# Weight slabs of eight blocks in place of sixteen in a five-mixer network on one core

## The chip, the core and the metric

The kernel runs on one core of a Trainium2 chip. The core has a matrix engine (TensorE, PE in the rows, with its weight loads as PEld), a vector engine (VectorE, DVE), an activation engine (ScalarE, ACT), a general engine (GpSimd, POOL) and an engine that here only issues transfers (SyncE, SP). Each runs its own list of instructions in order and waits for the others by semaphores. The metric is the device time of one execution in microseconds (us), the median of several runs.

## What is computed

A sequence of 512 tokens with 1024 features goes through a first block with three branches (a state space scan named SSD, a gated linear recurrence, an attention over a memory of 256 tokens), and then through four more layers, in this order: a diagonal state space mixer (s5), a sliding window attention (swa), a latent attention (mla) and a spatial gating unit (sgu). Cut to its frame:

```python
def first_block(x, mem, ...):
    h = rms_norm(x, norm_g[l])
    z, xbc, dt_raw, lru_gate, lru_x, q, gate_logits = jnp.split(h @ w_in[l], SPLIT_POINTS, axis=-1)
    xbc = jax.nn.silu(causal_dwconv(xbc, ssd_conv_w[l], ssd_conv_b[l]))
    y = ssd_scan(xs, dt, ...) + xs * ssd_d[l][:, None]
    y_ssd = rms_norm(y * jax.nn.silu(z), ssd_norm_g[l])
    y_lru = rg_lru(causal_dwconv(lru_x, ...), ...) * jax.nn.silu(lru_gate)
    y_mem = memory_attention(q, rms_norm(mem, mem_norm_g[l]), w_kv[l])
    merged = gates[0] * (y_ssd @ w_br_ssd[l]) + gates[1] * (y_lru @ w_br_lru[l]) + gates[2] * (y_mem @ w_br_mem[l])
    return rms_norm(x + merged @ w_out[l], final_g)

def second_block(x, ...):
    for branch in (s5_branch, swa_branch, mla_branch, sgu_branch):
        x = x + rmsnorm(branch(rmsnorm(x, pre_norm), ...), post_norm)
    return x
```

Each branch is a product with a large input weight, a mixer, a gate `silu(z)` and a product with an output weight. All of it is in float32.

## The kernel before

**Weights.** All weights stand in HBM as one list of 128x128 blocks in the order of their use, cut into slabs of SLAB blocks (128 partitions x SLAB*128 columns). SP loads slab after slab into the ring, a buffer of RING slabs (line 438, `ring<-slabs`); before the load of slab s it waits until slab s - RING has been used up. TensorE multiplies float32 values as two rounded parts: the weight's high part times the high and the low part of the input, and the weight's low part times the input's high part. So each slab is split: ScalarE copies it, rounded, into `ring_high` (`make_high`, line 443, a buffer of AHEAD slabs), and then VectorE subtracts this from the slab, into `ring_low` (`make_low`, line 448; GpSimd does the subtraction at some places of swa and mla). A block is then three matmuls in a row, at lines 486, 487 and 488. A few slabs are plain: they are used unsplit at line 485.

**Tiles.** An output tile is 128 features x 512 tokens in one PSUM bank. For an inner size of 1024 it takes eight blocks, 24 matmuls. So a slab of 16 blocks is two such tiles.

**What sets the order.** Each stage is a function with one program for each engine, written out by hand. A use (a tile's bank, or a point within a stage) that holds the last block of slab s is noted in `end_slab` as the one after which slab s + AHEAD is split. In the programs of ScalarE and VectorE, `split_high` and `split_low` stand at each tile: they do the split that hangs on this tile, and nothing where none does. `split_high` waits until slab s - AHEAD has been used, then for the load of s. `make_low` waits for the copy. `wait_slab` has TensorE wait for the subtraction before the first block of a slab.

**The places that the prediction speaks of.** `stage_xbc` is the start: the first slab is copied and subtracted there in four pieces of 512 columns (lines 883 and 788), so that TensorE can begin with the first; then come the norm of the input and 24 tiles, which VectorE convolves (lines 668 and 670). `stage_ssd` has four groups g with four tiles z(g, j) each. For each j VectorE forms exponents (line 1088, eight instructions), ScalarE takes their exponential (`decays`, line 1157, two instructions), and VectorE multiplies by a mask (line 1118) and adds up an output (lines 1042 to 1053). ScalarE's `silu_z` stands behind `decays`, and it begins with `split_high`. On VectorE `split_low` stands behind the exponents. In the s5 layer's glu stage ScalarE has the split, the sigmoid of a glu tile (line 2977) and the gated product's high part (line 3028) for each tile, and VectorE the low part (line 3032), for which the next product waits.

## Time and profile before

| | us |
|---|---|
| median of 3 runs | 2144.12 (2143.81 to 2145.57) |
| the profiled execution | 2148.43 |
| its span, first to last instruction | 2146.3 |
| TensorE busy | 1979.9 (92%) |
| VectorE busy | 1337.9 (62%) |
| ScalarE busy | 862.5 (40%) |
| GpSimd busy | 466.7 (22%) |

| stretch, us | length | PE busy | DVE busy | ACT busy | what runs |
|---|---|---|---|---|---|
| 0 to 185 | 185 | 156.0 | 156.5 | 68.7 | start, norm, xbc |
| 185 to 341 | 156 | 136.5 | 136.8 | 99.1 | SSD |
| 341 to 1060 | 719 | 700.9 | 375.9 | 259.1 | gates, recurrence, memory, output |
| 1060 to 1330 | 270 | 244.2 | 148.5 | 98.6 | s5 |
| 1330 to 1700 | 370 | 344.5 | 244.6 | 154.4 | swa, start of mla |
| 1700 to 2020 | 320 | 299.6 | 195.3 | 148.9 | mla, start of sgu |
| 2020 to 2146 | 126 | 98.2 | 80.2 | 33.8 | sgu, end |

Busy times are of one execution. Where the busy time of an engine nearly fills a stretch, that engine sets the pace there; where several have gaps, their waits for one another do. The mean granted clock of TensorE is 0.972.

### The profile page before, as it was taken

What the parts mean: (1) busy time and instruction counts of PE and PEld (TensorE: products, weight loads), DVE (VectorE), ACT (ScalarE), POOL (GpSimd) and SP (SyncE); (2) the same over time, 40 slices, a digit from 0 to 9 for tenths busy, and PEclk for the clock granted to TensorE, in tenths of its full rate; (3) what the DMA queues carried; (4) which work ended last, traced back from release to release, by engine and by line L of the source; (5) the groups of instructions that cost most, each with busy time, mean ns of one, the idle gap of its engine ahead of it and who ended that gap; (6) DMA issues with size and microseconds to landing.
All of it is one profiled execution on the core that took longest, in us unless ns stands there. A gap on an engine that the chain in (4) does not pass through costs nothing.

```text
span 2146.3 us, 24904 instructions
## 1 busy us (share of the span) xinstructions
PE 1979.9 (92%) x9910; PEld 1556.6 (73%) x9910; DVE 1337.9 (62%) x1935; ACT 862.5 (40%) x1248; POOL 466.7 (22%) x393
## 2 busy tenths in 40 slices
PE   7798898999999999999999899988999999899986
PEld 5686776778567888768887676866777766578865
DVE  7997985636549236555557454677378477737474
ACT  5324566312278224422232343355352354434332
POOL 0574110535059403033300101011002010100001
PEclk9999999999999999999999999999999999999998
DMA  3234431234222434433556526211122210123211
GB/s 145 84 140 156 131 126 49 87 139 162 89 98 98 157 118 157 157 108 129 175 153 153 137 80 125 79 59 41 59 103 80 97 40 20 40 79 129 97 60 59
DMA packets 63890, 225.20 MB, mean 105 GB/s; under 512 B 14288, under 2 KB 31360, under 8 KB 43424
## 3 DMA queue, kind: packets, MB, share of 16 engines
q1 hardware_dynamic: 22896, 162.54, 21.9%
q0 software_dynamic: 19760, 45.83, 7.2%
q10 hardware_dynamic: 21120, 15.26, 3.2%
q8 instruction: 78, 1.28, 0.2%
q14 instruction: 36, 0.29, 0.0%
HBM read 208.72 MB, written 14.81 MB: 104 GB/s over the span
## 4 chain that ended last, share of the span: by engine, by line
PE 63%; DVE 11%; ACT 5%; issue 3%; ACTq 1%; DMA 1%; POOL 0%; DVEq 0%; POOLq 0%
PE bank L486 18%; PE bank L487 18%; PE bank L488 18%; PE bank L485 2%; DVE ring_low L448 2%; ACT ring_high L443 2%; PE bank L3421 1%; PE bank L3452 1%; ACTq L2596 1%; ACT swa_s L3313 1%; PE bank L621 1%; DVE lru_x L2028 1%; PE bank L2114 1%; DVE swa_s L3231 1%; PE bank L3437 1%
## 5 line engine op out<-in xcount | busy, mean ns | idle before, releaser
L486 PE MATMUL bank<-h_high,ring_high 128*128 128x512 f32 x1248 | 505.5, 405 | 47.0 <-DVE ring_low L448 13.9
L448 DVE TENSOR_TENSOR ring_low<-ring,ring_high 128x2048 fp32r<-128x2048 f32 x135 | 328.3, 2432 | 316.9 <-ACT ring_high L443 316.5
L487 PE MATMUL bank<-h_low,ring_high 128*128 128x512 f32 x1248 | 491.7, 394 | 0.0
L488 PE MATMUL bank<-h_high,ring_low 128*128 128x512 f32 x1248 | 491.3, 394 | 0.0
L443 ACT ACTIVATE ring_high<-ring 128x2048 fp32r<-128x2048 f32 x144 | 275.3, 1912 | 431.4 <-PE bank L488 424.5
L486 PEld LDWEIGHTS bank<-h_high,ring_high 128*128 128x128 f32 x1248 | 238.2, 191 | 113.9 <-issue 52.4
L487 PEld LDWEIGHTS bank<-h_low,ring_high 128*128 128x128 f32 x1248 | 238.4, 191 | 52.7 <-issue 4.6
L488 PEld LDWEIGHTS bank<-h_high,ring_low 128*128 128x128 f32 x1248 | 237.7, 190 | 51.0
L448 POOL TENSOR_TENSOR ring_low<-ring,ring_high 128x2048 fp32r<-128x2048 f32 x9 | 44.4, 4929 | 375.1 <-ACT ring_high L443 375.1
L486 PE MATMUL bank<-gated_high,ring_high 128*128 128x512 f32 x256 | 104.1, 407 | 8.3 <-DVE sq L3717 5.0
L487 PE MATMUL bank<-gated_low,ring_high 128*128 128x512 f32 x256 | 102.2, 399 | 0.0
L488 PE MATMUL bank<-gated_high,ring_low 128*128 128x512 f32 x256 | 101.8, 398 | 0.0
L486 PEld LDWEIGHTS bank<-gated_high,ring_high 128*128 128x128 f32 x256 | 49.1, 192 | 22.3 <-issue 7.5
L486 PE MATMUL bank<-ring_high,h_high 128*128 128x512 f32 (+1 forms) x160 | 60.5, 378 | 3.5 <-ACT u_tok L2730 2.1
L1307 ACT ACTIVATE sq<-bank 128x512 f32<-128x512 f32 x32 | 19.3, 603 | 104.5 <-PE bank L488 104.5
L487 PE MATMUL bank<-ring_low,h_high 128*128 128x512 f32 (+1 forms) x160 | 59.6, 373 | 0.0
L488 PE MATMUL bank<-ring_high,h_low 128*128 128x512 f32 (+1 forms) x160 | 59.6, 372 | 0.0
L3563 ACT ACTIVATE mla_s<-mla_s,mla_st 128x128 f32<-128x128 f32 (+1 forms) x64 | 36.0, 563 | 58.3 <-DVE mla_st L3475 56.1
L487 PEld LDWEIGHTS bank<-gated_low,ring_high 128*128 128x128 f32 x256 | 48.9, 191 | 11.8 <-issue 1.0
L488 PEld LDWEIGHTS bank<-gated_high,ring_low 128*128 128x128 f32 x256 | 48.9, 191 | 11.4
L485 PE MATMUL bank<-lru_x,ring 128*128 128x512 f32 x112 | 50.0, 609 | 3.6 <-DVE lru_x L1903 3.6
L486 PE MATMUL bank<-xs_high,ring_high 128*128 128x512 f32 x128 | 50.9, 397 | 1.1 <-DVE ring_low L448 1.1
(528 smaller groups left out, 3857.7 us busy)
## 6 DMA issues: line engine op xcount, KB each, us to landing
ring<-slabs SPq DMA_DIRECT2D x149, 1024.0 KB, 4.8
acs_rows<-acs_rows POOLq DMA_DIRECT2D x16, 512.0 KB, 4.6
s_outputs<-s_ca POOLq DMA_DIRECT2D x4, 1152.0 KB, 5.6
x<-xT SPq DMA_DIRECT2D x2, 2048.0 KB, 8.3
exp_acs<-acs_rows POOLq DMA_DIRECT2D x16, 256.0 KB, 8.8
s_b<-s_br POOLq DMA_DIRECT2D x8, 512.0 KB, 4.4
s_rows<-s_powers POOLq DMA_DIRECT2D x16, 256.0 KB, 6.6
s_inputs<-s_w POOLq DMA_DIRECT2D x8, 512.0 KB, 3.0
```

The costliest lines, as they stand in the source:

```text
L443: act.activation(self.ring_high[:, self.splits_before[s] % AHEAD, :], self.ring[:, s % RING, :], ACT.Copy)\
L448: dve.tensor_tensor(self.ring_low[:, s % RING, :], self.ring[:, s % RING, :], self.ring_high[:, self.splits_before[s] % AHEAD, :].bitcast( ...
L485: return pe.matmul(out, w, x, start=start, stop=stop)
L486: pe.matmul(out, w[0], x[0], start=start, stop=False)
L487: pe.matmul(out, w[0], x[1], start=False, stop=False)
L488: return pe.matmul(out, w[1], x[0], start=False, stop=stop)
L621: pe.matmul(C.bank[u.b][:, 0:n], C.ones[:], C.sq[:, i % 4, 0:n], start=(k == 0), stop=(k == len(grp) - 1)).then_inc(summed.sem, 1)
L2028: dve.tensor_tensor_scan(L.XL[:, m, :], L.R[:, m, :], q, 0.0, ALU.mult, ALU.add)\
L2114: mm = pe.matmul(C.bank[u.b][:], L.V[:, mt, a:a + P], L.PT[:, mt, :], start=(mt == 0), stop=(mt == 1))
L2596: act.dma_start(self.L.TZ[b % 2][16 * m:16 * m + 16, :, :], rows[:, :, 16 * m:16 * m + P])\
L3231: ins = dve.scalar_tensor_tensor(out=L.S[:, j % 2, n, e, lo:256], in0=C.bank[u.b][:, n % 2 * 256 + lo:n % 2 * 256 + 256], scalar=C.st[:, 1 ...
L3563: ins = act.activation(s, s, ACT.Exp, bias=st[:, 0, i:i + 1], accum_out=st[:, 1, i:i + 1])
```

## The change

The slab is halved, to eight blocks, and the ring and the ring of high parts hold twice as many: six slabs and four. The buffers are of the same size in bytes. A tile of eight blocks is now a slab. So a split of 128x1024 hangs on each such tile, where one of 128x2048 hung on every second, and the load of a slab is one of 512 KB. The tile that is split after tile t is t + 4, and the one loaded is t + 6. The rest of the diff fits the start stage to it: the four pieces are now halves of two slabs, each with its own load, and the points in the stage at which slabs end are three.

```diff
-SLAB = 16
-RING = 3
-AHEAD = 2
+SLAB = 8
+RING = 6
+AHEAD = 4
...
-    piece_high, piece_low, row_used = C.reserve("piece_high", 4), C.reserve("piece_low", 4), C.reserve("row_used", 6)
-    row_at = {0: 0, 1: 1, 2: 2, 3: 3, 4: 3, 5: 4, 6: 5}
-    piece = lambda k: slice(k * 4 * P, (k + 1) * 4 * P)
+    piece_high, piece_low, row_used = C.reserve("piece_high", 4), C.reserve("piece_low", 4), C.reserve("row_used", 4)
+    row_at = {0: 0, 1: 1, 2: 1, 3: 2, 4: 2, 5: 3, 6: 3}
+    piece = lambda k: (k // 2, slice(k % 2 * 4 * P, (k % 2 + 1) * 4 * P))
...
                 if k < 4:
                     dve.wait_ge(piece_high.sem, piece_high.at(k))
-                    dve.tensor_tensor(C.ring_low[:, 0, piece(k)], C.ring[:, 0, piece(k)], C.ring_high[:, 0, piece(k)].bitcast(F32),
+                    s, cols = piece(k)
+                    dve.tensor_tensor(C.ring_low[:, s, cols], C.ring[:, s, cols], C.ring_high[:, s, cols].bitcast(F32),
                                       ALU.subtract).then_inc(piece_low.sem, 1)
-                if k == 3:
-                    dve.wait_ge(piece_low.sem, piece_low.at(3))
+                if k in (1, 3):
+                    dve.wait_ge(piece_low.sem, piece_low.at(k))
                     dve.sem_inc(C.low_made, 1)
-            C.make_low(dve, 1)
+            C.make_low(dve, 2)
+            C.make_low(dve, 3)
...
-            for _, use in ends:
+            for _, use in ends[:2]:
                 C.split_low(dve, use)
...
             norm.done(dve, KD - 1)
+            C.split_low(dve, ends[2][1])
             C.split_low(dve, us[-1])
...
                 if k < 4:
-                    if k == 0:
-                        act.wait_ge(C.slab_loaded[0], 16)
-                    act.activation(C.ring_high[:, 0, piece(k)], C.ring[:, 0, piece(k)], ACT.Copy).then_inc(piece_high.sem, 1)
-                if k == 3:
-                    act.wait_ge(piece_high.sem, piece_high.at(3))
+                    s, cols = piece(k)
+                    if k in (0, 2):
+                        act.wait_ge(C.slab_loaded[s], 16)
+                    act.activation(C.ring_high[:, s, cols], C.ring[:, s, cols], ACT.Copy).then_inc(piece_high.sem, 1)
+                if k in (1, 3):
+                    act.wait_ge(piece_high.sem, piece_high.at(k))
                     act.sem_inc(C.high_made, 1)
-            C.make_high(act, 1)
+            C.make_high(act, 2)
+            C.make_high(act, 3)
```

VectorE in the SSD stage before, from the split that hangs on z(1, 0) to the mask product at j = 3 (the names are those of the kernel with a buffer's number; line 1088 is the exponents, 1118 the mask product, 448 the subtraction):

```order
L448 TENSOR_TENSOR ring_low_53<-ring_52,ring_high_54 128x2048
...
L1118 TENSOR_TENSOR decay_80<-decay_80,cb_masked_79 128x512 x2
L1088 TENSOR_SCALAR decay_80<-acs_rows_37_85,acs_tok_88 128x128 x8
L1118 TENSOR_TENSOR decay_80<-decay_80,cb_masked_79 128x512 x2
...
L1088 TENSOR_SCALAR decay_80<-acs_rows_36_84,acs_tok_88 128x128 x8
L448 TENSOR_TENSOR ring_low_53<-ring_52,ring_high_54 128x2048
L1118 TENSOR_TENSOR decay_80<-decay_80,cb_masked_79 128x512 x2
...
L1088 TENSOR_SCALAR decay_80<-acs_rows_37_85,acs_tok_88 128x128 x8
L1118 TENSOR_TENSOR decay_80<-decay_80,cb_masked_79 128x512 x2
```

The same place now (line numbers of the changed kernel are six higher here: 1094 is the exponents, 1124 the mask product):

```order
L448 TENSOR_TENSOR ring_low_53<-ring_52,ring_high_54 128x1024
...
L1124 TENSOR_TENSOR decay_80<-decay_80,cb_masked_79 128x512 x2
L1094 TENSOR_SCALAR decay_80<-acs_rows_37_85,acs_tok_88 128x128 x8
L448 TENSOR_TENSOR ring_low_53<-ring_52,ring_high_54 128x1024
L1124 TENSOR_TENSOR decay_80<-decay_80,cb_masked_79 128x512 x2
...
L1094 TENSOR_SCALAR decay_80<-acs_rows_36_84,acs_tok_88 128x128 x8
L448 TENSOR_TENSOR ring_low_53<-ring_52,ring_high_54 128x1024
L1124 TENSOR_TENSOR decay_80<-decay_80,cb_masked_79 128x512 x2
...
L1094 TENSOR_SCALAR decay_80<-acs_rows_37_85,acs_tok_88 128x128 x8
L448 TENSOR_TENSOR ring_low_53<-ring_52,ring_high_54 128x1024
L1124 TENSOR_TENSOR decay_80<-decay_80,cb_masked_79 128x512 x2
```

The two full subtractions of a group stood at j = 0 and j = 2; four half ones stand at each j now, the two added ones between exponents and mask product.

ScalarE at the end of the s5 glu stage, before (line 2977 is the sigmoid of a glu tile, 3028 the high part of the gated product):

```order
L3028 ACTIVATE gated_high_157<-s_glu_156 128x512
L2977 ACTIVATE s_glu_156<-bank,cols_58 128x512
L3019 ACTIVATE root_57<-z_155 128x512
L3028 ACTIVATE gated_high_157<-s_glu_156 128x512
L443 ACTIVATE ring_high_54<-ring_52 128x2048
L2977 ACTIVATE s_glu_156<-bank,cols_58 128x512
L3028 ACTIVATE gated_high_157<-s_glu_156 128x512 x2
```

And now:

```order
L3034 ACTIVATE gated_high_157<-s_glu_156 128x512
L443 ACTIVATE ring_high_54<-ring_52 128x1024
L2983 ACTIVATE s_glu_156<-bank,cols_58 128x512
L3025 ACTIVATE root_57<-z_155 128x512
L3034 ACTIVATE gated_high_157<-s_glu_156 128x512
L443 ACTIVATE ring_high_54<-ring_52 128x1024
L2983 ACTIVATE s_glu_156<-bank,cols_58 128x512
L3034 ACTIVATE gated_high_157<-s_glu_156 128x512 x2
```

The copy ahead of the last sigmoid is half as long, and another half now stands one tile earlier. On VectorE the subtraction ahead of the last low part is halved in the same way.

## Rows read from the trace of the kernel before

**Rows 1.** Waits of TensorE, whole span: engine, line, releaser: total us, times, longest.
```profile
PE bank L486 <- DVE ring_low L448: 18.2, 10, 9.9
PE bank L486 <- DVE ring_low L788: 12.5, 1, 12.5
...
PE bank L3213 <- ACT swa_pt L3330: 3.1, 1, 3.1
...
PE bank L3421 <- ACT mla_pt L3582: 1.7, 1, 1.7
```
**Rows 2.** Groups: line, engine, out<-in, shape, count | busy us, mean ns | idle before.
```profile
L448 DVE TENSOR_TENSOR ring_low<-ring,ring_high 128x2048 fp32r<-128x2048 f32 x135 | 328.3, 2432 | 316.9 <-ACT ring_high L443 316.5
L443 ACT ACTIVATE ring_high<-ring 128x2048 fp32r<-128x2048 f32 x144 | 275.3, 1912 | 431.4 <-PE bank L488 424.5
...
L788 DVE TENSOR_TENSOR ring_low<-ring,ring_high 128x512 fp32r<-128x512 f32 x4 | 2.7, 685 | 1.5 <-ACT ring_high L883 1.5
L883 ACT ACTIVATE ring_high<-ring 128x512 fp32r<-128x512 f32 x4 | 2.5, 619 | 1.7 <-DMA ring<-slabs 1.7
```
**Rows 3.** Timeline of VectorE, SSD group 1: start, duration, instruction [idle before].
```profile
232.09 2.29 DVE L448 TENSOR_TENSOR ring_low<-ring,ring_high 128x2048 fp32r<-128x2048 f32 x1 [0.30 <-ACT ring_high L443]
...
239.64 1.65 DVE L1088 TENSOR_SCALAR decay<-acs_rows,acs_tok 128x128 f32<-128x128 f32 x8
241.21 1.47 DVE L1118 TENSOR_TENSOR decay<-decay,cb_masked 128x512 f32<-128x512 f32 x2
...
249.26 2.29 DVE L448 TENSOR_TENSOR ring_low<-ring,ring_high 128x2048 fp32r<-128x2048 f32 x1 [2.50 <-ACT ring_high L443]
251.47 1.29 DVE L1118 TENSOR_TENSOR decay<-decay,cb_masked 128x512 f32<-128x512 f32 x2
```
**Rows 4.** Timeline of ScalarE, the same group.
```profile
230.15 1.91 ACT L443 ACTIVATE ring_high<-ring 128x2048 fp32r<-128x2048 f32 x1 [5.82 <-PE bank L488]
...
241.32 0.63 ACT L1157 ACTIVATE decay<-decay 128x512 f32<-128x512 f32 x1 [0.15 <-DVE decay L1088]
...
247.33 1.90 ACT L443 ACTIVATE ring_high<-ring 128x2048 fp32r<-128x2048 f32 x1
```
**Rows 5.** Timelines of the start: ScalarE's first piece, VectorE's split after the norm.
```profile
8.50 0.72 ACT L879 ACTIVATE h_high<-x,cols 128x512 fp32r<-128x512 f32 x1 [3.91 <-DMA cols<-cols]
10.96 0.63 ACT L883 ACTIVATE ring_high<-ring 128x512 fp32r<-128x512 f32 x1 [1.73 <-DMA ring<-slabs]
...
46.43 2.29 DVE L448 TENSOR_TENSOR ring_low<-ring,ring_high 128x2048 fp32r<-128x2048 f32 x1 [1.18 <-ACT ring_high L443]
```
**Rows 6.** Timeline of TensorE in the xbc stage, two of its waits.
```profile
72.52 0.77 PE L486 MATMUL bank<-h_high,ring_high 128*128 128x512 f32 x1 [9.92 <-DVE ring_low L448]
...
174.95 1.97 PE L977 MATMUL bank<-ident,xs 128*128 128x128 f32 x8 [2.41 <-DVE sq L670]
```
**Rows 7.** Timeline of TensorE in the memory stage, one of its waits.
```profile
839.74 0.36 PE L486 MATMUL bank<-mem_high,ring_high 128*128 128x256 f32 x1 [2.48 <-DVE ring_low L448]
```
**Rows 8.** Timelines at stage boundaries: memory attention, s5 glu, swa, mla.
```profile
888.85 2.29 DVE L448 TENSOR_TENSOR ring_low<-ring,ring_high 128x2048 fp32r<-128x2048 f32 x1 [3.68 <-ACT ring_high L443]
...
894.61 0.70 PE L2106 MATMUL bank<-ident,probs 128*128 128x128 f32 x2 [1.32 <-DVE probs L2141]
...
1272.40 1.92 ACT L443 ACTIVATE ring_high<-ring 128x2048 fp32r<-128x2048 f32 x1 [0.67 <-PE bank L488]
...
1280.46 0.51 PE L486 MATMUL bank<-gated_high,ring_high 128*128 128x512 f32 x1 [1.84 <-DVE gated_low L3032]
...
1396.46 2.29 DVE L448 TENSOR_TENSOR ring_low<-ring,ring_high 128x2048 fp32r<-128x2048 f32 x1 [11.66 <-ACT ring_high L443]
...
1709.97 4.58 PE L3421 MATMUL bank<-mla_k,mla_q 128*128 128x128 f32 x16 [1.59 <-ACT mla_k L3553]
```
**Rows 9.** DMA issues (KB each, median us to landing), and ScalarE's one late load.
```profile
ring<-slabs SPq DMA_DIRECT2D x149, 1024.0 KB, 4.8
...
865.32 1.92 ACT L443 ACTIVATE ring_high<-ring 128x2048 fp32r<-128x2048 f32 x1 [4.25 <-DMA ring<-slabs]
```

More of the change, by code:

```diff
@@ L880, in _ @@
                 if k < 4:
-                    if k == 0:
-                        act.wait_ge(C.slab_loaded[0], 16)
-                    act.activation(C.ring_high[:, 0, piece(k)], C.ring[:, 0, piece(k)], ACT.Copy).then_inc(piece_high.sem, 1)
-                if k == 3:
-                    act.wait_ge(piece_high.sem, piece_high.at(3))
+                    s, cols = piece(k)
[4 more added lines that the diff above has]
+                    act.wait_ge(piece_high.sem, piece_high.at(k))
                     act.sem_inc(C.high_made, 1)
-            C.make_high(act, 1)
+            C.make_high(act, 2)
+            C.make_high(act, 3)
             for i in range(KD):
                 norm.square(act, i)
-            for _, use in ends:
+            for _, use in ends[:2]:
                 C.split_high(act, use)
@@ L893, in _ @@
             norm.highs_on_act(act)
+            C.split_high(act, ends[2][1])
             C.split_high(act, us[-1])
```

## The prediction, made before the changed kernel ran

> **What bounds the kernel now.** First the busy shares by stretch: TensorE is busy for 92% of the span, so what can be won lies in its waits, unless its work changes, and it doesn't: the same matmuls run in the same order. In the first two stretches VectorE is as busy as TensorE, and there the two waits of one for the other have to be told apart. So next I read TensorE's waits, summed by line and releaser [rows 1]: the subtraction that makes a weight's low part is waited for ten times, 18.2 us, one of them 9.9, and once 12.5 us at the start. Then the groups that are halved [rows 2], and then the timelines of VectorE and ScalarE at the places where TensorE or VectorE waits for a split [rows 3 to 8]. What to look for there: a wait shown behind an instruction is worth something only if the engine that waits is late for the rest of its stage too.
>
> The profiled execution took 2148.43 us, 2.1 more than its span and 4.3 more than the median of the runs, 2144.12. The sum below is a difference, made against the profiled execution; I take it off the median.
>
> **The price of a half.** On ScalarE a copy of 2048 columns takes 1.91 us and one of 512 columns 0.62 [rows 2]. The straight line through both gives 0.84 ns a column and 0.19 us that don't scale, so 1024 columns take 1.05, and two of them 0.19 more than a whole one. On VectorE a whole subtraction takes 2.29 us where GpSimd is quiet, and the next instruction starts 2.21 after it [rows 3]. A piece of 512 takes 0.69 [rows 2], which puts a half at 1.2 busy and about 1.13 to the next start, 0.07 more a pair (0.15 if nothing overlaps). 144 copies and 135 subtractions so get 27 and 9 to 20 us of work more. Most of it is hidden: ScalarE stands idle 431 us before its copies and VectorE 317 before its subtractions [rows 2].
>
> **The start.** ScalarE starts on the input at 8.50 and on the first weight slab at 10.96, and waits 1.73 for it [rows 5]. The slab so came 2.4 after the input, which stands ahead of it on the same queue; half of it comes some 1.2 earlier (an estimate, from half of that time), and TensorE's first matmul with it: **-1.2** (0 to -1.7). After the norm VectorE waits 1.18 for a copy before its split at 46.43 [rows 5]; with a half it waits 0.3: **-0.9**. From there to 175 VectorE works with hardly a gap. So the wait of 9.92 at 72.52, half of all there is on subtractions, buys nothing: TensorE catches up and waits for the last convolutions at 174.95 again [rows 6]. In this stretch eleven whole subtractions cost 0.07 each more: **+0.7** (to +1.6).
>
> **SSD.** Here the change adds a wait. A group lasts 39 us (the stretch of 156 by four), and VectorE is idle in it only when it waits for a copy: 0.30 before z(g, 0)'s split and 2.50 before z(g, 2)'s [rows 3]. At z(g, 1), where no split hung, it went from the exponents (239.64) straight to the mask product at 241.21 [rows 3]. Now `split_low` stands between. The copy for it is queued on ScalarE behind both exponentials, and the second ends at 241.32 + 0.63 = 241.95 [rows 4]; at z(g, 2) the copy starts so, at 247.33, and the subtraction follows its end at once [rows 3, 4]. So the half copy ends near 242.95, VectorE stands for 1.7 in which it would have worked, and then subtracts for 1.1: 2.8 at z(g, 1), and the same at z(g, 3). Queued behind on VectorE are the mask product and the output sums, for which TensorE and then the next exponents wait. On the other side z(g, 2) waits 0.86 less and subtracts 1.08 less, and z(g, 0) saves 0.30 + 1.08. A group: 2 x 2.8 - 1.94 - 1.38 = +2.3, four of them **+9.1**. The bounds: -4.2, if the added waits were hidden (2 x 1.13 - 3.32 = -1.06 a group), and +14.6, if z(g, 0) saves nothing because TensorE's tile sets its time [rows 4]. I take the middle value, since each of its parts is a row of this stage.
>
> The Trainium skill, page "Perfetto Trace Analysis", section "Optimizing Scalar/DVE Operations", gives an overhead per instruction of some 93 ns on ScalarE and 60 on VectorE, advises larger operations where the engine is saturated, and says that breaking instructions up lets work end sooner where these engines aren't saturated but make others wait. The line through rows 2 gives 0.19 on ScalarE, about the profiled double that the page speaks of. By its overhead alone the two added subtractions of a group cost 0.12 us, SSD 0.5 in place of 9.1, and the sum would be near -15 (an estimate from the page). The page prices the cut, and not the hand-off between two engines that the cut adds.
>
> **Elsewhere.** The other eight waits on subtractions are 18.2 - 9.9 - 1.0 = 7.2 us; the longest is 2.48 at 839.74, where the whole split is queued behind a norm [rows 1, 7]. A half that was split a tile earlier ends 1.9 sooner or more, so all eight should go; where VectorE sets the pace they come back in part, and I take off 1.0: **-6.2** (-3 to -7.2).
>
> At the boundaries a whole copy or subtraction stands right before something for which TensorE waits. Memory attention: the subtraction at 888.85 ends just before the first maximum, and TensorE waits 1.32 for the first probabilities at 894.61 [rows 8]: 0.86 + 1.08 sooner, of which the wait takes **-1.3**. The s5 glu: the copy at 1272.40 stands before the last sigmoid, and a subtraction before the last low part, for which TensorE waits 1.84 at 1280.46 [rows 8]: -0.86 - 1.08 = **-1.9**. swa: the subtraction at 1396.46 waits for its copy and stands before the first logits [rows 8], and the cycle of logits, exponentials and sums that follows sets the pace of the stage: again 0.86 + 1.08, **-2.0**. mla: a copy stands before the first key, for which TensorE waits 1.59 at 1709.97 [rows 8]: **-0.9**. And twice a copy stands before the probabilities' move, waits of 3.1 and 1.7 [rows 1]: **-1.7**. These six give -7.8 together, from 0 (below) to -9.
>
> **Loads.** A slab of 1024 KB lands 4.8 us after its issue, and 149 of them in 2146 us make one every 14.4; half a slab lands in 2.4 to 4.8, and both halves in 9.6 at the worst. The one late load cost ScalarE 4.25 at 865.32 [rows 9]. Since a tile's load is issued six tiles ahead, where it was three slabs, I cost this at nothing.
>
> **Sum.** -1.2 - 0.9 + 0.7 + 9.1 - 6.2 - 7.8 = -6.3 us. From the median: 2144.1 - 6.3 = **2137.8**. A measurement of this kernel can tell about 0.2% from no change, 4.3 us.
>
> **Rivals.** *Slower: the added half takes the saved half's place.* At the boundaries the order of the glu stage shows a half more, one tile earlier, on the same engine. If ScalarE comes to the awaited step no sooner for that, the six boundaries give 0 in place of -7.8; with the other eight waits at half, -3.1, the sum is -1.2 - 0.9 + 0.7 + 9.1 - 3.1 = +4.6, and with SSD between 9.1 and its upper bound some +7: 2151. It decides from where the gains outside SSD fall below 9.1 - 4.3 = 4.8. For it: VectorE and ScalarE hand work to and fro at nearly every tile. Against it: at the boundaries the earlier half falls into waits of ScalarE for TensorE (0.67 before 1272.40, 11.66 on VectorE before 1396.46) [rows 8].
>
> *No change.* SSD costs 9.1 as worked out, the gains at the boundaries are half (-3.9), and the rest stands: -2.4, 2141.7; with the eight waits at half too, +0.7: 2145. Taken as 2144.
>
> *Faster: the hand-offs in SSD are hidden.* If TensorE's own chain in SSD has the slack, or ScalarE gets to the copy before its exponentials' end, SSD is at 0: 2144.1 - 15.4 = 2128.7. Against it: VectorE's gaps in a group sum to some 3 us, and the added ones to 5.6. (The overheads of the Trainium skill's page, named above, come out near this time too; no run so far shows it.)
>
> *It doesn't do what it says: half a transfer takes as long as a whole.* Then the start gains nothing, and a late load is late twice: 2139 to 2142.
>
> **How the numbers follow.** Forecast 0.46 (2132 to 2142: 0.36 faster, 0.10 within), slower 0.20, no change 0.14, SSD hidden 0.14, transfers 0.06 (half faster, half within). So faster 0.36 + 0.14 + 0.03 = 0.53, within 0.10 + 0.14 + 0.03 = 0.27, slower 0.20. The range reaches from 2128 to 2150: it leaves out half of the slower rival and a little of the hidden one. The forecast's own range is 2132 to 2142.
>
> **What would show it.** In the changed kernel's trace: the first matmul at 11.3, not 12.46; no wait of TensorE near 839; VectorE waiting 1.5 to 2 us for a copy right behind the exponents at z(g, 1) and z(g, 3), and an SSD group of 41.3 in place of 39; the last low part of the glu stage 1.9 earlier against the stage's begin. If the groups of SSD keep 39, the hand-offs are hidden; if waits on copies turn up before the awaited steps at the boundaries, the slower rival holds. The prediction is wrong as a whole if TensorE's busy time changes by more than a few us, since the sum takes it as fixed, or if waits for loads appear.

## The result, and the profile of the changed kernel

| | before | after |
|---|---|---|
| median of six executions, us | 2145.6 | 2131.77 |
| lowest to highest | 2143.81 to 2148.51 | 2127.6 to 2137.89 |
| profiled execution (its span) | 2148.43 (2146.3) | 2137.89 (2136.1) |
| TensorE busy | 1979.9 us, 92% | 1983.8 us, 93% |

The ratio of the times is **0.9934 [0.9915, 0.9954]**: the changed kernel is faster by 13.8 us at the medians. 2137.8 had been forecast from the first median, 2144.1, a gain of 6.3. The direction is right and the time lies in the range of 2128 to 2150, but it is 0.2 below the forecast's own range, 2132 to 2142, and the gain is more than twice what the sum said. The profiled execution of the changed kernel is the slowest of its six, 6.1 above their median. So the two traces, which are compared below, differ by 10.2 in their spans and not by 13.8.

First the page of the changed kernel: TensorE's and VectorE's busy shares, the two groups that were halved, and the slab loads (in the last line KB each and median us from issue to landing).

```profile
PE 1983.8 (93%) x9910; PEld 1561.4 (73%) x9910; DVE 1352.3 (63%) x2069; ACT 880.0 (41%) x1391; POOL 462.4 (22%) x402
...
L448 DVE TENSOR_TENSOR ring_low<-ring,ring_high 128x1024 fp32r<-128x1024 f32 x269 | 364.5, 1366 | 319.8 <-ACT ring_high L443 318.9
...
L443 ACT ACTIVATE ring_high<-ring 128x1024 fp32r<-128x1024 f32 x287 | 300.6, 1054 | 553.7 <-PE bank L488 535.8
...
ring<-slabs SPq DMA_DIRECT2D x296, 512.0 KB, 3.5
```

Against [rows 2]: a half copy takes 1.054 us, as the straight line through the two old sizes had it (1.05). A half subtraction takes 1.366 in the mean, not 1.2, and all of them 36 us more than the wholes, where 9 to 20 was expected. The excess is the first thing to be explained.

TensorE's waits over the whole span (line, releaser: total us, times, longest):

```profile
PE bank L983 <- DVE sq L670: 12.1, 3, 4.6
PE bank L486 <- DVE ring_low L789: 11.4, 1, 11.4
PE bank L486 <- DVE ring_low L448: 11.2, 7, 3.2
...
PE bank L1342 <- DVE root L1336: 8.7, 4, 5.2
...
PE bank L3427 <- ACT mla_pt L3588: 3.9, 3, 2.1
...
PE bank L3427 <- ACT mla_k L3559: 0.7, 1, 0.7
```

Against [rows 1], the waits on L448 fell from 18.2 to 11.2 and the one at the start from 12.5 to 11.4. The line of L1342 is one that the prediction never mentions: a norm's sum, waited for 5.2 us at once. The first line (xbc's last convolutions) and the last (mla's keys) were these in the kernel before:

```profile
PE bank L3421 <- ACT mla_k L3553: 7.6, 4, 2.1
...
PE bank L977 <- DVE sq L670: 3.7, 2, 2.4
```

Both kernels issue the same matmuls in the same order, so one can ask of each instruction how much later or earlier it starts in the one trace than in the other. Where this shift changes, time was won or lost. In us, as the two profiled executions have it (up to SSD's end by VectorE's instructions, for which TensorE waits there, behind it by TensorE's; the predictions are rounded):

| stretch | predicted | in the traces |
|---|---|---|
| start and the norm behind it | -2.1 | -2.9 |
| xbc, up to SSD's first exponents | +0.7 | +3.5 |
| SSD, four groups | +9.1 | +9.4 |
| right behind SSD, the next norm | 0 | -2.5 |
| gates, recurrence, memory, its attention | -7.5 | -8.8 |
| s5 up to the glu | 0 | +5.6 |
| s5 glu, the last low part | -1.9 | -1.9 |
| a slab that lands late, behind the glu | 0 | **+6.9** |
| swa | -2.0, -0.9 | -2.3, -2.2 |
| mla | -0.9, -0.9 | -0.8, **-9.2** |
| the rest | 0 | -4.9 |
| sum | -6.3 | -10.1 |

Three rows stand out where the experiments can tell the cause: xbc, the late slab and mla. They take these three and SSD apart.

### The profile page after: what moved, and what is told of

It reads as the page before. It is cut to its first block, busy times and chain, and to the rows that moved or that the text cites. A ratio compares the mean times of both kernels' runs of the same rounds, so it can differ in the third digit from the quotient of the medians.

```text
span 2136.1 us, 25599 instructions
## 1 busy us (share of the span) xinstructions
PE 1983.8 (93%) x9910; PEld 1561.4 (73%) x9910; DVE 1352.3 (63%) x2069; ACT 880.0 (41%) x1391; POOL 462.4 (22%) x402
## 4 chain that ended last, share of the span: by engine, by line
PE 67%; DVE 8%; ACT 4%; issue 3%; DMA 1%; ACTq 1%; POOL 0%; DVEq 0%; POOLq 0%
PE bank L486 19%; PE bank L487 19%; PE bank L488 19%; PE bank L485 2%; PE bank L3458 1%; PE bank L3427 1%; ACT swa_s L3319 1%; ACT ring_high L443 1%; PE bank L2120 1%; PE bank L621 1%; DMA ring<-slabs 1%; DVE ring_low L448 1%; ACTq L2602 1%; DVE lru_x L2034 1%; DVE swa_s L3237 1%
## 5 line engine op out<-in xcount | busy, mean ns | idle before, releaser
L448 DVE TENSOR_TENSOR ring_low<-ring,ring_high 128x1024 fp32r<-128x1024 f32 x269 | 364.5, 1366 | 319.8 <-ACT ring_high L443 318.9
L443 ACT ACTIVATE ring_high<-ring 128x1024 fp32r<-128x1024 f32 x287 | 300.6, 1054 | 553.7 <-PE bank L488 535.8
L448 POOL TENSOR_TENSOR ring_low<-ring,ring_high 128x1024 fp32r<-128x1024 f32 x18 | 54.2, 3010 | 356.6 <-ACT ring_high L443 356.6
L488 PEld LDWEIGHTS bank<-gated_high,ring_low 128*128 128x128 f32 x256 | 48.9, 191 | 11.4
```

Source lines behind the costliest of these rows:

```text
L443: act.activation(self.ring_high[:, self.splits_before[s] % AHEAD, :], self.ring[:, s % RING, :], ACT.Copy)\
L448: dve.tensor_tensor(self.ring_low[:, s % RING, :], self.ring[:, s % RING, :], self.ring_high[:, self.splits_before[s] % AHEAD, :].bitcast( ...
L488: return pe.matmul(out, w[1], x[0], start=False, stop=stop)
```

## Experiments

Each runs against the kernel before on the same chip, whose median was 2145.7 to 2146.4. Diffs are cut to the edit itself, and runs are compared by their medians.

### SSD: the subtraction one step later

In the changed kernel VectorE does in SSD what the prediction had worked out. Its timeline at z(g, 1) of group 1, and ScalarE's there:

```profile
241.46 1.66 DVE L1094 TENSOR_SCALAR decay<-acs_rows,acs_tok 128x128 f32<-128x128 f32 x8
244.76 1.23 DVE L448 TENSOR_TENSOR ring_low<-ring,ring_high 128x1024 fp32r<-128x1024 f32 x1 [1.65 <-ACT ring_high L443]
245.90 1.29 DVE L1124 TENSOR_TENSOR decay<-decay,cb_masked 128x512 f32<-128x512 f32 x2
...
243.15 0.63 ACT L1163 ACTIVATE decay<-decay 128x512 f32<-128x512 f32 x1 [0.15 <-DVE decay L1094]
243.69 1.04 ACT L443 ACTIVATE ring_high<-ring 128x1024 fp32r<-128x1024 f32 x1
```

After the exponents VectorE stands still for 1.65 until the copy, queued on ScalarE behind the second exponential, ends at 244.73; then it subtracts, and only then comes the mask product. In [rows 3] that product followed the exponents at once, 1.57 after their start; here it starts 4.44 after it. A hand-off costs 2.87 (2.8 predicted). A group lasts 41.4 in place of 39.1. To test that it is this order, and not the size, that costs, I moved the subtraction behind the mask product and the output sums of the same step (e3_ssd_late):

```diff
                         add_y(g, j - 1)
+                        C.split_low(dve, B["z", g, j][0])
                     if 4 * g + j + 1 < 4 * G:
                         exponents(4 * g + j + 1)
-                    if j < 3:
-                        C.split_low(dve, B["z", g, j + 1][0])
-                    elif g + 1 < G:
+                    if j == 3 and g + 1 < G:
                         ends(g + 1)
```

> The changed kernel, with VectorE's subtraction in the SSD stage moved on by one step: at z(g, 1) to z(g, 3) it stands behind the mask product and the output sums in place of right behind the exponents; ScalarE's program and everything else are as changed. Theory (the change's loss in SSD is VectorE's standing for a copy that is queued behind the exponentials): no wait of VectorE for a copy in SSD, a group takes 36 to 37.5 us in place of 41.4, and the time is 12 to 19 us shorter than the changed kernel's, some 2113 to 2120. Rival (SSD lost its time to more instructions, or TensorE's own chain sets the pace): the group stays above 39 us, and the time is within 5 us of the changed kernel's.

Measured: 2114.5, ratio 0.9848 [0.9829, 0.9868], 17.3 below the changed kernel. VectorE's timeline at the same place shows no wait left:

```profile
237.19 1.65 DVE L1094 TENSOR_SCALAR decay<-acs_rows,acs_tok 128x128 f32<-128x128 f32 x8
238.76 1.47 DVE L1124 TENSOR_TENSOR decay<-decay,cb_masked 128x512 f32<-128x512 f32 x2
...
242.67 1.22 DVE L448 TENSOR_TENSOR ring_low<-ring,ring_high 128x1024 fp32r<-128x1024 f32 x1
```

A group lasts 36.7. So VectorE's order sets SSD's time, and the hand-offs were on the path. The same edit in the kernel before, with its whole slabs, says what of this belongs to the size:

> The kernel before, whole slabs, with VectorE's subtraction in SSD moved on by one step as in the run with late halves. Theory: its one wait a group for a copy, 2.50 us, goes, a group takes 36.6 in place of 39.1, and the time is 8 to 11 us shorter than before, 2135 to 2138; the order of the step and the size of the slab are two things, and late halves keep the rest of the change's gain, some 20 us more. Rival (only halves profit, since a whole copy is then waited for at the next step): no more than 3 us shorter than before.

Measured: 2133.69, ratio 0.9941 [0.9924, 0.9957], 12.3 below the kernel before; and a group lasts 36.7 here too. Once no subtraction stands in front of the mask product, half slabs neither cost nor win anything in SSD: the old order cost 2.4 a group with wholes and 4.7 with halves.

### xbc: what makes the halves dear

VectorE's subtractions in the window from 46 to 176 us, grouped by shape, of the changed kernel:

```profile
L448 DVE TENSOR_TENSOR ring_low<-ring,ring_high 128x1024 fp32r<-128x1024 f32 x20 | 33.2, 1658 | 1.6 <-ACT ring_high L443 1.4
```

and of the kernel before:

```profile
L448 DVE TENSOR_TENSOR ring_low<-ring,ring_high 128x2048 fp32r<-128x2048 f32 x11 | 27.4, 2495 | 1.2 <-ACT ring_high L443 1.2
```

A half takes 1.66 here against 1.22 in SSD, a whole 2.49 against 2.29. GpSimd is busy for 88 of these 130 us, and for 18 of 145 in SSD. The theory: a VectorE instruction that begins while one of GpSimd's runs is held until that one ends, once each, so that two short instructions are held twice. It was tried from both sides. First, the kernel before with each of xbc's subtractions cut into two, back to back (e1_xbc_cut):

```diff
+            for half in (slice(0, SLAB * P // 2), slice(SLAB * P // 2, SLAB * P)):
+                d = dve.tensor_tensor(self.ring_low[:, s % RING, half], self.ring[:, s % RING, half],
+                                      self.ring_high[:, h % AHEAD, half].bitcast(F32), ALU.subtract)
+            d.then_inc(self.low_made, 1)
...
-                    C.split_low(dve, u)
+                    C.split_low_cut(dve, u)
```

> The kernel before, with one thing of the change alone: in the xbc stage VectorE does each subtraction of 128x2048 as two of 128x1024, one right behind the other; copies, loads and slabs stay whole. Theory (a subtraction that finds GpSimd busy waits for the end of GpSimd's instruction, so that the loss goes by the number of subtractions): the halves take about 1.6 us in the mean, as the 1.66 of the changed kernel in this stretch, VectorE's subtractions there sum to some 33 us in place of 27, and the time is 2 to 6 us longer. Rival (a fixed price per instruction, 0.07 to 0.15 us): the mean is 1.2 us beside a slowdown in proportion, 1.35 at most, and the time is 0.7 to 1.5 us longer.

Measured: 2155.67, ratio 1.0043 [1.0029, 1.0057], 9.3 slower than before. The twenty halves took 1.47 in the mean, between the two theories. Of the ten pairs five take 2.35 to 2.41, as where GpSimd is quiet, three 2.57 to 2.83, and two 4.19 and 4.49: some are held, and not each. Together they take 28.6 us, where the ten wholes took 25.1. The larger part of the loss lies elsewhere. The cut shifted the moment at which four small scans meet GpSimd's work. VectorE's scans and one of GpSimd's instructions, in this kernel:

```profile
157.93 9.16 DVE L838 TENSOR_TENSOR_SCAN acs<-dt_tmp,dt_tmp 32x128 f32<-32x128 f32 x4
...
159.45 2.68 POOL L2475 TENSOR_TENSOR s_ca<-s_ca,s_ca_tmp 128x1152 f32<-128x1152 f32 x1
```

and the same scans in the kernel before, where GpSimd was at another step:

```profile
151.89 1.36 DVE L828 TENSOR_TENSOR_SCAN acs<-dt_tmp,dt_tmp 32x128 f32<-32x128 f32 x4
```

Each scan ends where one of GpSimd's 2.3 to 2.7 us ends: 9.16 in place of 1.36. VectorE is 16 us late behind them. A wait for a transfer at the end of the stage, 7.16 in the kernel before, falls away, and 7.6 are left at SSD's first exponents (192.68 against 185.07). So the collisions are real, but what they cost hangs on what happens to meet.

From the other side, the changed kernel with xbc's subtractions taken over two slabs at once, so that they have the old length (e4_xbc_pairs):

```diff
-                    C.split_low(dve, u)
+                    C.split_low_pairs(dve, u, i == len(tiles) - 1)
...
+                    dve.tensor_tensor(self.ring_low[:, r:r + 2, :], self.ring[:, r:r + 2, :],
+                                      self.ring_high[:, k:k + 2, :].bitcast(F32), ALU.subtract).then_inc(self.low_made, 2)
```

> The changed kernel, with VectorE's subtractions in the xbc stage done two slabs at a time in one instruction of 128x2048, as before the change; copies and loads stay halves. Theory (the wait for GpSimd goes by the number of subtractions): VectorE's subtractions there sum to 27 us in place of 33, the stage gets 4 to 8 us shorter, and the time 2 to 6 us shorter than the changed kernel's. Rival (fixed price per instruction): 0.7 to 1.5 us shorter.

Measured: 2131.57 (the changed kernel has 2131.77), no change, against both theories. The edit did to VectorE what it should: between 43 and 180 us its subtractions take 30.6 us for 36.7. But the stage did not end sooner, and one line tells why, SSD's first exponents on VectorE, with the wait in front of them. In this kernel, in which VectorE's last convolution came 3 us sooner (the view ends behind four of the eight instructions):

```profile
186.82 0.87 DVE L1114 TENSOR_SCALAR decay<-acs_rows,acs_tok 128x128 f32<-128x128 f32 x4 [6.50 <-DMA acs_rows<-acs_rows]
```

in the changed kernel:

```profile
185.70 1.66 DVE L1094 TENSOR_SCALAR decay<-acs_rows,acs_tok 128x128 f32<-128x128 f32 x8 [2.32 <-DMA acs_rows<-acs_rows]
```

and in the kernel before:

```profile
185.07 1.66 DVE L1088 TENSOR_SCALAR decay<-acs_rows,acs_tok 128x128 f32<-128x128 f32 x8 [7.16 <-DMA acs_rows<-acs_rows]
```

A transfer of the decay sums ends last in all three. GpSimd issues it, after an earlier transfer of its own has landed: in the kernel before, in the changed kernel and in this one at

```profile
181.19 0.53 POOL L1138 DMA_DIRECT2D acs_rows<-acs_rows  x1 [4.35 <-DMA s_outputs<-s_ca]
...
181.13 0.53 POOL L1144 DMA_DIRECT2D acs_rows<-acs_rows  x1 [4.65 <-DMA s_outputs<-s_ca]
...
181.85 0.53 POOL L1164 DMA_DIRECT2D acs_rows<-acs_rows  x1 [4.22 <-DMA s_outputs<-s_ca]
```

VectorE came to xbc 2.9 us sooner than before, lost 8.3 there and was 5.5 later at its last convolution. The kernel before had 7.16 in hand at that place, and the changed one still has 2.32. So SSD starts 0.6 later because the transfer lands 0.6 later, and not because of VectorE's loss. The +3.5 of the table is these 0.6 and the 2.9 won at the start, which this wait swallows. In e1_xbc_cut VectorE was so late that no such wait was left, and there the loss did show. The prediction had followed TensorE's wait at 174.95 [rows 6] and not looked at what VectorE waits for behind it.

### The late slab: GpSimd's transfers held back

The chain of waits of the changed kernel, near 1307 us (start, us, what):

```profile
1306.95 0.25 PE bank L488
1307.20 0.02 issue
1307.21 16.74 DMA ring<-slabs
...
1324.04 1.06 ACT ring_high L443
...
1326.27 0.70 DVE root L1336
...
1327.10 2.04 PE bank L1342 x2
```

A load that takes 3.5 us at the median takes 16.74 here. The timelines of the three engines show its price: ScalarE's copy waits for it, VectorE's subtraction for the copy, and the norm's sum, queued behind the subtraction, keeps TensorE waiting.

```profile
1324.04 1.06 ACT L443 ACTIVATE ring_high<-ring 128x1024 fp32r<-128x1024 f32 x1 [4.53 <-DMA ring<-slabs]
...
1325.12 1.22 DVE L448 TENSOR_TENSOR ring_low<-ring,ring_high 128x1024 fp32r<-128x1024 f32 x1 [8.41 <-ACT ring_high L443]
1326.27 0.69 DVE L1336 TENSOR_TENSOR root<-root,sq 128x512 f32<-128x512 f32 x1
...
1327.10 2.04 PE L1342 MATMUL bank<-root,ones 128*128 128x512 f32 x2 [5.22 <-DVE root L1336]
```

The DMA view of 1296 to 1326 us shows what the load competed with (the window's sum; per queue packets, MB and share of the 16 engines' time; per issue count, KB, median us to landing):

```profile
DMA packets 1444, 5.00 MB, mean 167 GB/s; under 512 B 224, under 2 KB 240, under 8 KB 1443
...
q0 software_dynamic: 723, 2.36, 56.5%
q1 hardware_dynamic: 720, 2.62, 37.2%
...
ring<-slabs SPq DMA_DIRECT2D x5, 512.0 KB, 11.0
swa_bias<-bias_rows POOLq DMA_DIRECT2D x8, 256.0 KB, 12.2
```

Eight transfers of 256 KB, issued by GpSimd for the next stage, hold more than half of the engines' time. In the kernel before a slab was 16.2 us on its way there too, but it was not needed for 21. To test it, the changed kernel with these eight transfers held until the last tile of the s5 output product (e5_bias_later):

```diff
-                side.pool(pool)
+                side.pool(pool, post.end)
...
         pool.wait_ge(s.sem, s.base + 16)
+        C.full(pool, end)
         for a in range(8):
```

> The changed kernel, with GpSimd's eight transfers of the swa bias held until the last tile of the s5 output product is done, some 20 us later than in the changed kernel; nothing else is moved. Theory (these transfers make the slab loads issued at 1302 to 1313 land 11 to 17 us after their issue, and the half kernel needs one of them 11.2 us after its issue): no wait of ScalarE for a slab there, no wait of 5 us of TensorE for the norm's sum near 1322, and the time is 5 to 8 us shorter than the changed kernel's, 2124 to 2127. Rival (the load is as late wherever the transfers stand, or the time comes back behind it): a wait for a slab turns up later, and the time is within 2 us of the changed kernel's.

Measured: 2125.43, ratio 0.9902 [0.9887, 0.9916], 6.3 below the changed kernel, where 6.9 had been lost in the trace; no copy waits for a slab there any more. The wait belongs to these transfers.

### mla: which half matters

Behind its start the stage won 9.2 where 0.9 had been expected. In the kernel before, at one of four like places, GpSimd's own subtraction and VectorE's four probabilities (128 to 512 columns wide; the view names the first):

```profile
1732.24 4.57 POOL L448 TENSOR_TENSOR ring_low<-ring,ring_high 128x2048 fp32r<-128x2048 f32 x1 [90.01 <-ACT ring_high L443]
...
1734.27 3.60 DVE L3483 TENSOR_SCALAR mla_s<-mla_s,mla_st 128x128 f32<-128x128 f32 x4
...
1743.17 1.25 PE L3421 MATMUL bank<-mla_k,mla_q 128*128 128x128 f32 x5 [2.05 <-ACT mla_k L3553]
```

and in the changed kernel:

```profile
1733.51 2.37 POOL L448 TENSOR_TENSOR ring_low<-ring,ring_high 128x1024 fp32r<-128x1024 f32 x1 [8.65 <-ACT ring_high L443]
...
1736.47 1.27 DVE L3489 TENSOR_SCALAR mla_s<-mla_s,mla_st 128x128 f32<-128x128 f32 x4
```

Four instructions of 1.27 together take 3.60 where the first is held until GpSimd ends at 1736.81; the logits, their exponentials and the next keys follow in a chain, and TensorE waits 2.05 at its end. The half of 2.37 is over at 1735.88, before VectorE's list begins. The theory was that length decides. So I cut GpSimd's subtraction in the kernel before into two, back to back, with the same lines as in e1_xbc_cut (e2_mla_pool_cut):

> The kernel before, with one thing alone: in the mla stage GpSimd does each of its five subtractions of 128x2048 as two of 128x1024; nothing else is moved. Theory (four times a list of VectorE's instructions on the probabilities, line 3483, stands until GpSimd's long subtraction has ended, 3.6 us where it takes 1.3 elsewhere): those lists take 1.3 to 2, and the time is 4 to 9 us shorter. Rival (the mla gain of the changed kernel comes from ScalarE's halved copies): no change within 1 us.

Measured: 2146.85, ratio 0.9997 [0.9987, 1.0008]: no change, and the theory in this form is wrong. The two lists:

```profile
1730.98 4.70 POOL L472 TENSOR_TENSOR ring_low<-ring,ring_high 128x1024 fp32r<-128x1024 f32 x2 [90.01 <-ACT ring_high L443]
...
1733.01 3.54 DVE L3493 TENSOR_SCALAR mla_s<-mla_s,mla_st 128x128 f32<-128x128 f32 x4
```

When the first half ends one instruction of VectorE slips in, and the second half holds the next one: the list takes 3.54 all the same. What counts is whether GpSimd subtracts while the list runs, be it in one piece or two. To test this, the kernel before with its whole subtractions, each held until VectorE's colliding list is done (e7_mla_pool_held):

```diff
             for u in splits:
+                for i, (z, _) in enumerate(zb):
+                    if u is z and C.to_split(u) and 0 < i:
+                        pool.wait_ge(pn.sem, pn.at(2 * i))
+                for i, (k, _) in enumerate(kb):
+                    if u is k and C.to_split(u) and 1 < i:
+                        pool.wait_ge(pn.sem, pn.at(2 * i - 1))
                 C.split_low(pool, u)
```

> The kernel before, with GpSimd's whole subtractions in the mla stage held until VectorE has done the probabilities that it would collide with (a wait for that step's semaphore); sizes and copies stay. Theory (VectorE's list on the probabilities stands until GpSimd's instruction ends, and that is what the mla stage lost): the list takes 1.3 us and no longer 3.6 at all four places, and the time is 4 to 9 us shorter than before. Rival (the changed kernel's mla gain comes from ScalarE's halved copies, or from the earlier loads): within 1.5 us of before. A middle result is possible if GpSimd, starting later, meets the next reductions of VectorE.

Measured: 2132.55, ratio 0.9938 [0.9923, 0.9952], 13.5 below the kernel before, about 10 of it in the stage. The two instructions now stand one behind the other:

```profile
1727.26 1.28 DVE L3483 TENSOR_SCALAR mla_s<-mla_s,mla_st 128x128 f32<-128x128 f32 x4
...
1728.67 4.56 POOL L448 TENSOR_TENSOR ring_low<-ring,ring_high 128x2048 fp32r<-128x2048 f32 x1 [93.44 <-DVE mla_s L3483]
```

One wait on a semaphore, with nothing halved, gives what the whole change gave. The larger part of the changed kernel's net gain in the traces, 9.2 of 10.2, thus looks like a side effect: shorter and earlier subtractions on GpSimd most of which happen to miss VectorE's list.

### Put together

The changed kernel with SSD's subtraction later and the transfers held (e6_late_and_bias):

> The changed kernel with both: late subtractions in SSD and the bias transfers held. If the two are at different places and add up: 2114.5 less 5 to 8, 2106 to 2110. If the bias part comes back behind it: 2112 to 2116.

Measured: 2104.67, ratio 0.9808 [0.979, 0.9825], the fastest of all. 17.3 and 6.3 add up to 23.6, and 27.1 was measured; the 3.5 more stay unexplained. Then the same with GpSimd's halves held in mla too (e10_late_bias_held):

> The changed kernel with late subtractions in SSD, held bias transfers, and GpSimd's half subtractions in mla held until VectorE has done the probabilities. Two collisions of 2.5 us are left in mla in the run without the last step (line 3489 takes 2.5 us there twice). If they cost what the whole ones cost the kernel before: 2104.7 less 4 to 6, 2099 to 2101. If a later start only moves the collision to the next reductions: 2103 to 2106.

Measured: 2105.64, no further gain: the two collisions left in e6_late_and_bias (one instruction of 2.54 at 1729.97, one of 2.55 at 1805.77) are gone, and TensorE's waits in mla are the same as with them. And the kernel before with both edits that it can use, SSD's subtraction later and GpSimd held (e11_before_late_held):

> The kernel before, whole slabs, with the late subtraction in SSD and GpSimd's held subtractions in mla. If the two add up: 2146 - 12.3 - 13.5 = 2120. It tells what the smaller slabs are worth by themselves, when neither order has these two faults: the changed kernel with all three steps is expected 18 to 21 us faster than this one, since the waits for splits at the stage boundaries stay. Rival (the smaller slab's gain was mostly the chance that it moved GpSimd's subtractions out of VectorE's way): less than 8 us.

Measured: 2122.29, ratio 0.9888 [0.9874, 0.9903]. This is the fair comparison of the two sizes: with SSD, mla and the late slab put right in both, half slabs are worth 2122.3 - 2105.6 = 16.7 us, a little less than the 18 to 21 expected. The prediction's terms outside these and xbc (-1.2 - 0.9 - 6.2 - 7.8) sum to -16.1, but the 16.7 hold xbc's part too, so the two can't be set equal.

One more place where halves are dear is the recurrence, where two halves in a row take 3.80 and one instruction over both 2.63; three of its six batches were taken in pairs, on top of e10_late_bias_held (e12_lru_pairs):

```diff
-                for m in range(b, b + NB):
-                    C.split_low(dve, g[m][0])
+                C.split_low_pairs(dve, [g[m][0] for m in range(b, b + NB)])
```

> As the run with late, bias and held, and in the recurrence stage VectorE does the two subtractions of a batch as one of 128x2048 where the buffers allow it (three of six batches). Theory (each separate subtraction can meet a GpSimd instruction once; two halves in a row took 3.7 there, a whole one 2.6): the three batches are 1.1 us shorter each, and the time 2 to 3.3 us. Rival (no lock, only a fixed price): 0.3 us.

Measured: 2105.37. The four executions lie between 2101.3 and 2113.4, too far apart to tell 2 or 3 us from nothing. The traces tell more. TensorE's first matmul behind the last of the three pairs, and the same one in e10_late_bias_held:

```profile
669.20 0.47 PE L500 MATMUL bank<-h_high,ring_high 128*128 128x512 f32 x1 [2.12 <-DVE ring_low L475]
```

```profile
668.62 0.47 PE L486 MATMUL bank<-h_high,ring_high 128*128 128x512 f32 x1 [1.07 <-DVE ring_low L448]
```

VectorE has less work with the pair, but the first tile has to wait for the whole pair and no longer for its own half. So this run doesn't tell what a shorter time on VectorE would be worth there.

## Why the prediction was right where it was, and where it was wrong

**The start** held as far as it goes: the first matmul starts at 11.38 (11.3 predicted), and the part of the norm behind it came 0.8 sooner. But none of it reaches SSD, as the lines of xbc show. The wait stays, only shorter, since the input still stands ahead on the same queue. From TensorE's timeline:

```profile
11.38 0.77 PE L486 MATMUL bank<-h_high,ring_high 128*128 128x512 f32 x1 [11.38 <-DVE ring_low L789]
```

**SSD** held in its mechanism and its size: +9.4 for +9.1, each hand-off 2.87 for 2.8, the group 41.4 for 41.3. e3_ssd_late shows that it was on the path. Right behind it 2.5 come back, since TensorE's wait of 2.5 for ScalarE's squares of the next norm is gone. The rival that SSD's hand-offs are hidden (2128.7) came closer to the measured median than the forecast did, and is false all the same. (Its counter-argument set VectorE's gaps of some 3 us a group against added ones of 5.6; the added waits alone are 2 x 1.65, the rest is work.) Nor did the Trainium skill's overhead per instruction ("Perfetto Trace Analysis", section "Optimizing Scalar/DVE Operations") give the price here: by it SSD costs 0.5, and the traces have 9.4; what cost was that one engine had to wait for the other.

**The waits on subtractions and the boundaries** held within 2 us: the glu -1.9 exactly, swa's start -2.3 for -2.0, mla's start -0.8 for -0.9, the stretch from the gates to the memory -8.8 for -7.5. The wait at 839.74 [rows 7] is gone; waits on subtractions of 0.96 and 1.06 stay at 675.09 and 687.32, and one of 2.57 at 1100.03 is now put down to one. The slower rival, that the added half takes the saved half's place, finds little support: an added copy at 1412.29 stands in front of swa's first exponentials, VectorE waits 1.37 for them, and by the next exponentials that is made good.

**xbc is wrong**, in its path and in its size. The sum adds the start's -2.1 and xbc's +0.7 as if VectorE's work set the moment at which SSD begins. In the traces GpSimd's transfer of the decay sums sets it: in place of -1.4, +0.6 came, though VectorE was 2.9 sooner at xbc's start and 5.5 later at its end. The size failed at "eleven whole subtractions cost 0.07 each more: **+0.7** (to +1.6)": the duration of a half was taken from pieces and wholes where GpSimd is quiet, and xbc is where it is busy most. VectorE lost 8.3, which stayed hidden in that wait.

**Loads are wrong.** "I cost this at nothing" rested on six tiles of lead and 4.8 us a slab. The row that spoke against it was shown: the one late load of 4.25 at 865.32 [rows 9]. What was not looked up is which other queue is at work when a load is slow, and how soon the slab is needed there. The term is +6.9, and e5_bias_later gives 6.3 of it back.

**mla is wrong**, by the most: -10.0 for -1.8. The prediction read ScalarE's copy before the first key and never asked GpSimd, which does that stage's subtractions. The wait list had the sign of it, four waits of TensorE on the keys with 7.6 us together, which the sum left out. e7_mla_pool_held shows the cause: without the collisions the kernel before is about 10 faster in that stage.

The three misses are +2.8, +6.9 and -8.2 against the sum, and nearly cancel. Add -0.8 at the start, +0.3 in SSD, -1.3 from the gates to the memory, -1.6 in swa, and what the sum had at nothing: -2.5 behind SSD, +5.6 in s5 and -4.9 elsewhere (1.6 behind the glu, 2.6 in swa, 0.7 in sgu). That makes -3.7, which is, up to rounding, the distance from -6.3 to the -10.1 of the traces. So the number in the range is partly luck. By its own sign the prediction fails as a whole: it named waits for loads, and one appeared.

The +5.6 in s5 was not tested. In the changed kernel's trace the granted clock of TensorE is 0.50 (1.2 GHz) from 1127.3 to 1134.1 and from 1192.1 to 1199.0, after it had stood idle for 3.0 and 4.2 us; in the kernel before it is 1.00 (2.4 GHz) at both places, after 2.5 and 2.8. There the shift grows by 2.3 and 3.8. The six executions of the changed kernel lie in the order of their mean granted clocks, from 2127.6 at 0.972 to 2137.89, the profiled one, at 0.966. And e7_mla_pool_held, whose code is that of the kernel before up to mla, is 7.0 us ahead of it in the traces when mla begins. So rows of a few us that no experiment backs may belong to the execution and not to the change.

From the -10.1 to the -13.8 of the medians it is the two profiled executions that lie above their medians, by 6.1 and by 2.8. Part of the first is a wait of TensorE on a transfer in s5, 5.0 us in this profile and 1.7 to 3.6 in the profiles of three other kernels with halves (e3_ssd_late, e4_xbc_pairs, e5_bias_later); why it varies was not settled. e7_mla_pool_held gains 13.5 where 10 show in its stage; the interval of its ratio, 10.3 to 16.5 us, just leaves room for that.

## What to carry to other kernels

When a unit of work is halved, count the places where the added half puts a second engine's result in front of a queue, and move it behind what others wait for: the order was worth as much here (17.3 us) as the size by itself (16.7). Take an instruction's duration from the stretch it runs in, with what GpSimd does there beside it, since two short instructions can meet GpSimd's twice. A sum that comes out right can hold misses that cancel, so compare stage by stage where the two traces drift apart, and before a saving is believed, see what ends last behind it.

## What the runs showed of the hardware

Some of VectorE's instructions that begin while GpSimd subtracts stand until it ends and then take their usual time: four of 1.27 together took 3.60, the first of them ending 0.08 behind GpSimd's 4.57. Not all stand: during the same 4.57 a copy from a bank took 0.56 (at 1733.40), and during GpSimd's next subtraction (1764.58 to 1769.18) four maxima (TENSOR_REDUCE) took 0.28 to 0.68, as without it. Two short GpSimd instructions in a row block as long as one, with one VectorE instruction in between (3.54). The Trainium skill, page "SBUF — State Buffer", section "Who interferes with whom", has this as an exclusive lock on a port pair that the two engines share, held for the whole instruction; the trace agrees, and at these places it cost the kernel before about 10 us. Scans of 32x128 are held too, 9.16 for four in place of 1.36. And GpSimd is held in turn: a product of 128x1152 that takes 2.3 alone took 3.23 around a half subtraction of VectorE's (at 166.43 in the changed kernel) and 4.30 around a whole one (at 166.56 in the kernel before).

And a 512 KB load of 3.5 us took 16.7 while eight 256 KB transfers of another queue were under way. The DMA engines were more than nine tenths busy there (56.5% and 37.2% for the two queues) at a mean of 167 GB/s. The Trainium skill, page "DMA: Bandwidth & Descriptors", section "Queues, rings and completion order", says that each DMA engine takes its queues in turn, packet by packet. The runs neither show nor refute this: the counts of that window, 723 and 720, are what was issued in it, and from 1308 to 1318, while loads of both queues were under way, the trace counts 327 packets of GpSimd's queue against 98 of the slabs'. Its packets also took longer each, as the two shares show.
